# Feature scale ahead of the turn, token factor behind it, shift added by GpSimd

**Trace summary.** The page is one execution under the profiler, slowest core; times in us unless marked ns, Lnnn a source line. Parts: engine busy times, 40 slices in busy tenths (PEclk is TensorE's granted clock), DMA queues, the critical chain, the costliest instruction groups (busy, mean ns, idle before and its releaser), DMA issues.

```text
span 783.5 us, 10397 instructions
## 1 busy us (share of the span) xinstructions
PE 741.1 (95%) x4035; PEld 410.6 (52%) x4035; DVE 231.2 (30%) x648; ACT 166.2 (21%) x371; POOL 49.0 (6%) x72
## 2 busy tenths in 40 slices
PE   4799989999999999999989999999999899999995
PEld 4388458764344444433568866865333434333443
DVE  2300441531112111110389953253212111212124
ACT  3120240440100100010330775163011001001003
POOL 5013000000000000000100000000110000001100
PEclk9899999999999999999999999999999899999998
DMA  8999999799999999999999357749999997899991
GB/s 302 401 395 379 409 409 431 279 378 425 427 428 423 429 426 426 425 427 424 398 397 368 139 216 320 325 171 367 423 429 425 426 426 294 343 426 426 417 378 57
DMA packets 43666, 290.18 MB, mean 370 GB/s; under 512 B 4545, under 2 KB 6029, under 8 KB 30546
## 3 DMA queue, kind: packets, MB, share of 16 engines
q1 hardware_dynamic: 38192, 277.88, 86.6%
q0 software_dynamic: 4640, 10.41, 3.5%
q10 hardware_dynamic: 770, 1.06, 0.4%
HBM read 286.16 MB, written 8.52 MB: 376 GB/s over the span
## 4 chain that ended last, share of the span: by engine, by line
PE 83%; DMA 7%; DVE 3%; issue 2%; ACT 2%; POOL 1%; SPq 1%; PEld 0%; DVEq 0%; PEldq 0%; POOLq 0%
PE ps L555 80%; DMA ring<-in_conv_w 4%; DMA ring<-in_w_in_ab 3%; DVE work L2013 1%; PE ps L794 1%; PE ps L867 1%; SPq L490 1%; DVE xT L1765 1%; PE ps L1144 0%; PE ps L835 0%; ACT work L1377 0%; POOL work L1610 0%; ACT work L1373 0%; DVE work L1837 0%; DVE work L1844 0%
## 5 line engine op out<-in xcount | busy, mean ns | idle before, releaser
L555 PE MATMUL ps<-ring,work 128*64 128x512 f32 x1088 | 304.1, 595 | 1.1 <-DVEq L1725 0.5
L555 PEld LDWEIGHTS ps<-ring,work 128*64 128x64 f32 x1088 | 93.9, 137 | 143.7 <-issue 143.2
L555 PE MATMUL ps<-back,ring 128*128 128x256 f32 x656 | 145.6, 382 | 5.0 <-ACT back L1336 1.9
L555 PEld LDWEIGHTS ps<-back,ring 128*128 128x128 f32 x656 | 122.9, 190 | 26.9 <-issue 4.2
L555 PE MATMUL ps<-bench,work 128*64 128x512 f32 x208 | 93.1, 596 | 0.0
L555 PE MATMUL ps<-spare,work 128*64 128x512 f32 x176 | 77.6, 594 | 0.0
L555 PE MATMUL ps<-back,work 128*64 128x512 f32 x160 | 72.0, 597 | 0.0
L2013 DVE TENSOR_TENSOR work<-work,ps 128x256 f32<-128x256 f32 x34 | 19.5, 615 | 142.6 <-PE ps L555 142.3
L2228 DVE SCALAR_TENSOR_TENSOR work<-work,dw 128x256 f32<-128x256 f32 x120 | 50.8, 479 | 1.0
L1403 ACT ACTIVATE work<-ps 128x512 f32<-128x512 f32 x15 | 9.0, 597 | 179.6 <-PE ps L555 179.6
L1673 POOL DMA_INDIRECT part<-hbuf,row_at x14 | 14.3, 1020 | 522.3 <-PE ps L794 273.1
(11 more groups left out here) (265 smaller groups left out, 631.8 us busy)
## 6 DMA issues: line engine op xcount, KB each, us to landing
ring<-in_moe_w SPq DMA_DIRECT2D x60, 2048.0 KB, 18.5
ring<-in_w_ada SPq DMA_DIRECT2D x21, 2048.0 KB, 19.2
bench<-in_moe_w SPq DMA_DIRECT2D x11, 2048.0 KB, 17.8
spare<-in_moe_w SPq DMA_DIRECT2D x10, 2048.0 KB, 20.1
back<-in_moe_w SPq DMA_DIRECT2D x9, 2048.0 KB, 18.1
ring<-in_conv_w SPq DMA_DIRECT2D x6, 2048.0 KB, 27.9
ring<-in_moe_w SPq DMA_DIRECT2D x6, 1024.0 KB, 30.1
ring<-in_w_in_ab SPq DMA_DIRECT2D x2, 2048.0 KB, 26.1
```

What stands on the lines that cost most here:

```text
L555: return nc.tensor.matmul(out, lhsT, rhs, start=start, stop=stop, skip_group_check=True)
```

**Starting point.**

- median of 3 runs: 787.2 us (785.9 to 791.26)
- span of the profiled execution: 783.5 us
- TensorE busy: 741.1 us (95%)
- VectorE, ScalarE, GpSimd busy: 231.2, 166.2, 49.0 us
- chain that ended last: TensorE 83%, DMA 7%, VectorE 3%
- moved from and to HBM: 376 GB/s over the span

**Computes.**

```python
def channel_mixer(x, l, shift, scale, gate):
    h = rmsnorm(x, norm_ffn_g[l]) * (1 + scale) + shift
    return x + gate * hierarchical_moe(h, router_grp[l], router_exp[l], moe_w1[l], moe_w3[l], moe_w2[l])

def hierarchical_moe(h, w_grp, w_exp, w1, w3, w2):
    g_prob = softmax(t @ w_grp);  g_idx = argmax(g_prob)          # 4 groups
    e_logits = (t @ w_exp)[g_idx]; top_v, top_i = top_k(e_logits, 2)
    ...                                                            # SwiGLU experts, weighted sum
```

**Change tried.** Six things change, in both layers:

- VectorE multiplies each chunk of `xT` by its feature scale (`xgain`), one pair of chunks behind the residual; there is no product with rstd over all tokens and features any more, and no `hT` for the experts.
- TensorE turns `xgain` instead of `hT`: four chunks ahead of the last chunk of the output projection, four after it, and none behind the modulation rows.
- The router products go with them: chunks 0 to 3 ahead of the last output chunk.
- The sum of squares is a product with 32 columns of ones for each chunk, in four column groups, which a second product of `root` with ones adds up while it turns them to one value for each token.
- ScalarE copies the turned chunks to `htok` with the token's factor as scale; it clears the result banks later than before.
- The shift is turned to rows, written to a small DRAM tensor, read back broadcast to all partitions (1 MB for each layer, on GpSimd's queue), and added to `htok` by GpSimd in four additions of 128x512.

```diff
+            def token_sums(n, start, stop):
+                for k in range(start, stop):
+                    pe.wait_ge(sq_ready, DC * n + k + 1)
+                    q = slice(k % 4 * 32, k % 4 * 32 + 32)
+                    last = mm(ps_count[q, :], ones[:, 0:32], sq[:, k, :], k < 4, k >= 4)
+                if stop == DC:
+                    last.then_inc(ss_done, 1)
+            def turn_tokens(l, half):
+                pe.wait_ge(hpre_ready, DC * (2 * l + 1) + 4 * half + 4)
+                for g in range(2):
+                    for k in range(4 * half, 4 * half + 4):
+                        last = nc.tensor.transpose(ps[:, 2 * half + g, (k % 4) * P:(k % 4 + 1) * P],
+                                                   xgain[:, k, g * TG:(g + 1) * TG], ident)
+                    last.then_inc(htok_done, 1)
+            def turn_shift(l):
+                for g in range(2):
+                    last = nc.tensor.transpose(ps_turned[:, g, :], mod[:, l, 24:32, g], ident)
+                last.then_inc(shift_turned, 1)
+            def route_early(l, n):
+                token_sums(n, 0, 4)
+                pe.wait_ge(x_ready, DC * n + 4)
+                logits(l, 0, 4)
+                turn_tokens(l, 0)
+            def route_late(l, n):
+                for k in range(4, DC):
+                    pe.wait_ge(x_ready, DC * n + k + 1)
+                    if k < DC - 1:
+                        logits(l, k, k + 1)
+                token_sums(n, 4, DC)
+                logits(l, DC - 1, DC)
+                turn_tokens(l, 1)
...
                     if n == 1 and m == DC - 2:
-                        for k in range(DC // 2):
-                            norm_sum(1, k)
+                        route_early(0, 1)
                 last.then_inc(tiles_used, 1)
-            norm_sums(1, DC // 2)
+            route_late(0, 1)
...
             def moe(l, n):
-                logits(l, 0, DC)
                 pe.wait_ge(root_ready, n + 1)
                 for g in range(2):
-                    last = mm(ps_root[:, g:g + 1], root[0:1, g * TG:(g + 1) * TG], ones[0:1, 0:1], False, True)
+                    last = mm(ps_root[:, g:g + 1], root[:, g * TG:(g + 1) * TG], ones[:, 0:1])
                 last.then_inc(route_done, 1)
                 pe.wait_ge(mod_taken, (4, 8)[l])
                 for j in range(len(ADA_ROOT[l])):
                     ada_rows(ADA_ROOT[l], j)
-                for k in range(DC):
-                    pe.wait_ge(h_ready, DC * n + k + 1)
-                    for g in range(2):
-                        last = nc.tensor.transpose(ps[:, 2 * g + k // 4, (k % 4) * P:(k % 4 + 1) * P],
-                                                   hT[:, k, g * TG:(g + 1) * TG], ident)
-                        if k % 4 == 3:
-                            last.then_inc(htok_done, 1)
                 pe.wait_ge(mask_ready, l + 1)
...
+            def norm_tokens(n, start=0):
+                if start == 0:
+                    load_sqrt()
+                squares(n, start, DC)
+                act.wait_ge(ss_done, n + 1)
+                nc.scalar.activation(root[:, :], ps_count, ACT.Copy).then_inc(root_ready, 1)
+                act.wait_ge(route_done, n // 2 + 1)
+                nc.scalar.activation(token_root[:, :], ps_root, ACT.Sqrt, bias=eps[:, 0:1],
+                                     scale=1.0 / (32 * D)).then_inc(rtok_ready, 1)
+            def copy_shift(l):
+                act.wait_ge(shift_turned, l + 1)
+                if l:
+                    act.wait_ge(s_shift, 32)
+                nc.scalar.activation(shift_low[:, :, :], ps_turned, ACT.Copy).then_inc(shift_copied, 1)
...
             def moe_act(l):
-                for n, b in enumerate((0, 2, 1, 3)):
-                    act.wait_ge(htok_done, 4 * l + n + 1)
-                    rows = slice((b % 2) * 64, (b % 2 + 1) * 64)
-                    nc.scalar.activation(htok[:, b // 2, :].rearrange("t (k p) -> t k p", k=DC)[:, :, rows],
-                                         ps[:, b, :].rearrange("t (p k) -> t k p", k=DC),
-                                         ACT.Copy).then_inc(htok_ready, 1)
-                for n, b in enumerate((0, 2, 1, 3)):
-                    act.wait_ge(htok_ready, 4 * l + n + 1)
-                    last = nc.scalar.activation(ps[:, b, :], cst[:, 0:512], ACT.Copy, scale=0.0)
-                last.then_inc(y_zeroed, 1)
+                act.wait_ge(rtok_ready, 2 * l + 2)
+                for b in range(4):
+                    act.wait_ge(htok_done, 4 * l + b + 1)
+                    nc.scalar.activation(half_rows(b), ps[:, b, :].rearrange("t (p k) -> t k p", k=DC),
+                                         ACT.Copy, scale=rtok[:, b % 2:b % 2 + 1]).then_inc(htok_scaled, 1)
+                take_part(ADA_ROOT[l])
                 act.wait_ge(gexp_in, l + 1)
...
                 take_low(0, l * PAIRS)
+                act.wait_ge(htok_scaled, 4 * l + 4)
+                for b in range(4):
+                    last = nc.scalar.activation(ps[:, b, :], cst[:, 0:512], ACT.Copy, scale=0.0)
+                last.then_inc(y_zeroed, 1)
...
+            def spread_shift(l):
+                pool.wait_ge(shift_copied, l + 1)
+                pool.dma_start(shift_dram[l].rearrange("(g k p) -> k g p", g=2, p=P), shift_low[:, :, :]).then_inc(s_shift, 16)
+                pool.wait_ge(s_shift, 32 * l + 16)
+                if l == 0:
+                    pool.wait_ge(pv_done, 1)
+                pool.dma_start(shift_rows.rearrange("p g d -> p (g d)"),
+                               shift_dram[l].unsqueeze(0).to_broadcast([P, 2 * D])).then_inc(s_shift, 16)
+            def add_shift(l):
+                pool.wait_ge(s_shift, 32 * (l + 1))
+                for b in range(4):
+                    pool.wait_ge(htok_scaled, 4 * l + b + 1)
+                    a = b // 2 * TW
+                    nc.gpsimd.tensor_tensor(half_rows(b), half_rows(b),
+                                            shift_rows[:, b % 2, a:a + TW].rearrange("t (p k) -> t k p", k=DC),
+                                            ALU.add).then_inc(htok_ready, 1)
...
-            def norm_moe(n):
-                norm_root(n)
-                for k in range(DC):
-                    V.tensor_tensor(hT[:, k, :], xT[:, k, :], rstd[:, :], ALU.mult).then_inc(hpre_ready, 1)
+            def weigh_tokens(n, k):
+                l = n // 2
+                dve.wait_ge(x_ready, DC * n + k + 1)
+                for g in range(2):
+                    t = slice(g * TG, (g + 1) * TG)
+                    last = V.tensor_scalar(xgain[:, k, t], xT[:, k, t], gain[:, l, 1, k, g:g + 1], None, ALU.mult)
+                last.then_inc(hpre_ready, 1)
...
                 for k in range(DC):
                     ready(k)
+                    if behind is not None and k > 1 and k % 2 == 0:
+                        behind(n, k - 2)
+                        behind(n, k - 1)
...
+                if behind is not None:
+                    behind(n, DC - 2)
+                    behind(n, DC - 1)
```

More of the change, by code:

```diff
@@ L153, in backbone @@
              conv_ln_g, conv_ln_b, conv_w2, conv_b2, router_grp, router_exp, moe_w1, moe_w3, moe_w2,
-             final_g, shape_consts, hbuf, yrows, y_prompt, y_sample, state_k, state_v):
+             final_g, shape_consts, hbuf, yrows, shift_dram, y_prompt, y_sample, state_k, state_v):
     with ExitStack() as ctx:
@@ L170, in backbone @@
         ps_shift = ps[:, 4, NT + 40:NT + 80].rearrange("p (g e) -> p g e", g=2)
-        ps_root = ps[:, 4, NT + 80:NT + 82]
+        ps_root = ps[:, 5, NT:NT + 2]
+        ps_count = ps[:, 5, 0:NT]
+        ps_turned = ps[0:DC, 6, 0:2 * P].rearrange("k (g p) -> k g p", g=2)
         ring = sb("ring", [P, SLOTS, DC * TW])
@@ L260, in backbone @@
         zero = work[:, 6144 - NT:6144]
+        xgain = work[:, 5808 - DC * NT:5808].rearrange("p (k t) -> p k t", k=DC)
+        shift_rows = work[:, 6 * P:6 * P + 2 * D].rearrange("p (g d) -> p g d", g=2)
+        shift_low = rstd[0:DC, 0:2 * P].rearrange("k (g p) -> k g p", g=2)
         eps = sb("eps", [P, 1])
@@ L314, in backbone @@
         dw_turned = sem("dw_turned")
-        dw_ready = sem("dw_ready")
         s_kv = sem("s_kv")
@@ L318, in backbone @@
         s_xt = sem("s_xt")
-        s_vt = sem("s_vt")
         s_prep = sem("s_prep")
@@ L362, in backbone @@
         csq_ready = sem("csq_ready")
-        var_done = sem("var_done")
         croot_ready = sem("croot_ready")
@@ L370, in backbone @@
         s_fin = sem("s_fin")
+        shift_turned = sem("shift_turned")
+        shift_copied = sem("shift_copied")
+        s_shift = sem("s_shift")
+        rtok_ready = sem("rtok_ready")
+        htok_scaled = sem("htok_scaled")
         gexp_in = sem("gexp_in")
@@ L418, in backbone @@
         out_t = sem("out_t")
-        out_ready = [sem(f"out_ready{b}") for b in range(4)]
+        out_ready = [sem(f"out_ready_{h}") for h in ("low", "high")]
         s_out = sem("s_out")
```

(69 more changed lines are left out.)

**Predicted.** The prediction took TensorE's program order to bound the kernel where the change acts, with the first gather 1.5 to 2.2 us earlier in each layer. Sum: 787.2 - 1.8 - 2.0 = 783.4 us, range 778.5 to 788.0.

**Outcome.** New time over old: 1.0111, so slower.

The changed kernel takes 797.27 us (median of 4 runs, 795.59 to 800.14), the kernel before 788.09 us (4 runs, 785.9 to 791.26). The ratio is 1.0111, with a 95% interval of 1.0078 to 1.0144: slower by 1.1%, some 9 us. The prediction said 783.4 us, in 778.5 to 788.0.

The account below looks back on a forecast made before the run.

Parts of the forecast that it names:

- fit behind the modulation rows: Ahead of the experts: ScalarE's scaled copies and GpSimd's four additions, about 1.1 us each, fit behind TensorE's modulation rows.
- the strongest way to the other side: GpSimd's strided additions take twice as long, slow VectorE's router chain; first gather about 2.5 us later each layer; 792 us.
- The gain that was forecast: Ahead of the experts in each layer: first gather 1.5 to 2.2 us earlier; the sum takes off 1.8 and 2.0.
- the bound right up to the rank products: Before the first gather: TensorE's program order bounds the kernel, its matmuls nearly back to back.
- the 2 us of transposes: Between modulation rows and rank products: transposes leave, rank products follow at once, about 2 us a layer.
- the token factor: Ahead of the experts: the token factor comes only about half a microsecond earlier.
- The last residuals: Around the last output chunk: chunk about 1.8 us later, and four VectorE multiplications, about 0.8 us, ahead of the last residuals.
- The norm sum: On TensorE: the norm sum on 32 columns saves another 2 us or so of two times 1.9 us.
- The weight stream: After layer 0's experts: the stream moves with TensorE, which waits 29.68 us for convolution weights, so the gain passes there.

**Why the prediction was wrong.**

**The cause of the loss.** The changed kernel is 1.1% slower (797.27 us against 788.09) because GpSimd's additions of the shift run beside VectorE's router chain, the small operations that pick each token's experts, and stop it. From the first logits operation to the mask of the chosen experts the chain takes 8.87 and 8.91 us in the two layers, and took 4.47 in both before: 8.8 us in all. With the eight additions alone left out, everything else of the change kept, the kernel takes 787.87 us, the time of the kernel before (ratio 1.0008, 0.9977 to 1.0040), and the chain takes 4.48 and 4.47 us. With the additions kept but held back until the mask is ready, it takes 4.47 and 4.46 us.

**The step that failed.** The prediction said that ScalarE's copies and GpSimd's additions, about 1.1 us each, "fit behind the modulation rows". The additions do end before they are needed: the last at 161.44 us in layer 0, the first gather of tokens begins at 167.60. What was priced was only their own length, not what they do to VectorE beside them, which has 14 small elementwise operations there on the path to the rank products (TensorE's matmuls on the mask that count each expert's tokens). An addition of 128x512 takes 1.5 us, not 1.1, and four times in a row an operation of 0.17 to 0.19 us waited until one ended: 1.40, 1.25, 1.47 and 0.97 us.

The prediction did name a slower router chain beside the additions as the strongest way to the other side, with 792 us. The sum put it at nothing all the same, and the range ended at 788.0. Its price was too low as well: 2.5 us a layer at the first gather, where 4.0 and 4.9 us were measured. And it had the gather wait for the additions, which it did not; it waited for the late mask.

The Trainium skill, "SBUF — State Buffer", section "Who interferes with whom", states this rule: VectorE and GpSimd share a pair of ports under an exclusive lock, held for a whole instruction, and a VectorE instruction with two SBUF inputs contends with a GpSimd instruction that reads SBUF, while tensor_reduce on trn2 never does. By that rule, the trace agrees: the operations with two inputs in SBUF ended with the additions, and the TENSOR_REDUCE operations kept their 0.16 to 0.21 us. An operation with one input in PSUM took 0.19 us beside a running addition. The same section lets tensor_scalar take part in its two-port modes; with the additions behind the mask, such an operation with one tensor input took 1.29 us instead of 0.17.

**The gain that was forecast.** The prediction wanted 1.8 to 2.0 us a layer, mainly from TensorE's transposes that no longer stand between the modulation rows (matmuls with the streamed weights `w_ada`) and the rank products. With the additions left out this should have been seen, and the kernel was only level with the old one. In layer 0 of its trace 0.93 us are gained. The forecast took TensorE for the bound right up to the rank products. But the modulation rows took 3.68 us where they had taken 5.22, because they ran at full clock (granted clock 1.00 from 149 to 157 us, against 0.66 from 150 to 155 us in the kernel before; 3.68 us in all five traces of the new order, 5.19 to 5.36 in the three of the old one), and they ended at 154.7 us; the mask came at 156.2. TensorE stood idle for 1.72 us ahead of the rank products: the 2 us of transposes had been lying beside VectorE's chain, and once they and the slow rows were gone that chain of 4.47 us was the bound. In the kernel before, the mask was ready at 156.09 us and the rank products began at 157.32, so taking the transposes away could give at most 1.2 us there and not 2.

In layer 1 of the same trace the granted clock was 0.50 from 519.5 to 524.0 us, the 1.2 GHz level, and the token factor came 23.55 us after the first residual, against 21.02 before. This ate the gain and more. The same matmuls ran at full clock in the trace of the changed kernel (1.00 from 527 to 532 us; the factor after 21.51 us) and with its additions cut in quarters (21.52), and the clock was down again without the broadcasts (23.55) and with the additions behind the mask (22.87); in three traces of the old order the factor came after 21.02 us each time. So it is not a fixed price of the order, but even at full clock layer 1 gained nothing ahead of the token factor. What decides the clock there stays open: TensorE had been busy for 3.30 of the 4.5 us before the fall, and for 3.81 of 5.0 us at the like place of the changed kernel, where it did not fall.

**What held, and what did not.** The token factor came 0.34 us earlier in layer 0 (forecast: about half a microsecond), but 0.49 us later in layer 1. The last residuals were forecast some 2.6 us later, 1.8 for TensorE's work ahead of the last output chunk and 0.8 for four multiplications. Counted from the first residual they came 2.7 us later in layer 0, but 3.8 in layer 1; where the other 1.2 us come from is not shown. The four multiplications took 0.88 us. The norm sum took TensorE 1.67 us in layer 0 instead of 4.13, so it gave the 2 us expected of it. The weight stream moved with TensorE: its wait of 29.7 us kept its length and began 7.74 us later, 3.5 of which lie before the change. The broadcasts of the shift, 1 MB a layer, cost nothing measurable: with additions and broadcasts left out the time is 788.81 us, with the additions alone left out 787.87.

**What stays open.** The loss could be taken out of the changed kernel, but not rebuilt in full in the old one. There, eight additions of 128x256 a layer, about 0.77 us each, stretched the chain to 7.0 us, and the time did not change measurably (ratio 1.0002, 0.998 to 1.0024). Additions as long as those of the change were not tried there. How much of a longer chain the old order hides beside its transposes is therefore only bounded: 2.6 us of chain left 1.4 to 1.7 us at the first expert of its trace. The share of the collision in the late gather with the additions held back is open too, since that gather had to wait for the last addition as well (163.19 us, and it began at 163.61).

**What to carry to other kernels.**

Work given to an idle GpSimd isn't free if VectorE is on the path at that moment: look in the timeline for what VectorE does in that stretch, and count up to one whole GpSimd instruction as the wait of each small elementwise operation with two SBUF inputs, not a share of its time. Shorter GpSimd instructions make each wait shorter but give more of them (the chain went from 8.9 to 6.7 us, with 4.47 undisturbed), and held back behind the mask they stopped the next operations instead, and the kernel took 795.39 us. And before a block of work is taken off TensorE's order, ask what ran beside it: the next bound here, VectorE's chain, was only 1.2 to 1.3 us away (its mask was ready at 156.09 and 527.17 us before, and the rank products began at 157.32 and 528.44).

**What the runs showed of the hardware.**

- A VectorE operation on eight elements per partition and with two SBUF inputs went from 0.17 to as much as 1.44 us beside GpSimd additions of 1.5 us (on 32 elements from 0.19 to 1.47), to 0.75 beside those of 0.77, and to 0.45 beside those of 0.48. Reductions beside the same additions kept their 0.16 to 0.22 us.
- GpSimd's float32 addition took 1.49 us for 128x512 with a strided operand (5.98 / 4) and 0.77 us for 128x256 (6.18 / 8), where a VectorE TENSOR_TENSOR of 128x256 takes 0.35 us (2.77 / 8).
- Behind 6 us without work, TensorE's rank products and first gather in layer 1 ran at the 1.2 GHz level: 1.03, 1.44 and 3.70 us against 0.52, 0.82 and 2.62.
- The same matmuls ahead of layer 1's token factor ran at full clock in some executions (granted clock 1.00 from 527 to 532 us in the changed kernel) and at the 1.2 GHz level in others (0.50 from 519.5 to 524.0 us with the additions left out).
